# Strassen-Winograd products for the gate projections of two token mixers

### Which function is being tuned?

```python
def token_mixer(h, w_in, pool_w, pool_scale, rel_bias, lb, norm_g, w_branch, w_out):
    proj = h @ w_in
    (a, q, k, v, qi, ki, wi, hq, hf, hi, hg, gates) = jnp.split(proj, MIX_SPLITS, axis=-1)
    y_a = pool_mixer(a, pool_w, pool_scale)
    y_b = sparse_attention(...)
    y_c = hgrn2(hq, hf, hi, hg, lb, norm_g)
    g = jax.nn.sigmoid(gates.reshape(B, S, 3, D_MODEL))
    merged = (g[:, :, 0] * (y_a @ w_branch[:POOL_WIDTH])
              + g[:, :, 1] * (y_b @ w_branch[POOL_WIDTH:POOL_WIDTH + ATTN_WIDTH])
              + g[:, :, 2] * (y_c @ w_branch[POOL_WIDTH + ATTN_WIDTH:]))
    return merged @ w_out
```

### What does the change do?

Each gate block is now computed as a 2x2 block product, with 512 input features by two tiles of output features, and 128 tokens, as the quarters. Seven products (numbered 1, 5, 6, 2, 7, 3, 4 in the order in which they run) replace eight; each is eight 128x128 weight tiles against 128 token columns, and a block's products are split into a first part (1, 5, 6, 2) and a last part (7, 3, 4), which stand where the two units stood. VectorE makes four sums of the activations once in a mixer (`combine_mixer_h`). In each block GpSimd makes the sums of weights t1 and t2, and VectorE t3 and t4, of 128x1024 each. ScalarE copies product 1 out, VectorE adds the products together in seven sums of 128x256, and ScalarE applies the sigmoid to the sums. The sums t1, t2 and t4 lie in the ring that holds the weights of the modulation, so GpSimd starts no load of those from the end of the feed-forward part ahead of a mixer until the last gate product is done.

```diff
+        gate_first, gate_sum_2, gate_sum_2_5, gate_sum_3 = [proj[:, QI + i] for i in range(4)]
+        GATE_BLOCKS = 6
+        GATE_ORDER = (1, 5, 6, 2, 7, 3)
+        GATE_SUMS = ("sum_2", "sum_2_5", "c11", "sum_3", "c22", "c12", "c21")
...
+        def product_made(s, b, n):
+            if n == 4:
+                return s_unit, unit0[s, "gates"] + 2 * b + 2
+            return s_gate_product, len(GATE_ORDER) * (gate_blocks_before(s) + b) + GATE_ORDER.index(n) + 1
...
+        def gate_quarter(s, b, c, half):
+            return quarter((by_name[s, "gates"].first + b) % SLOTS, c, half)
+        def gate_sums(s, b):
+            t1, t2, t4 = [ada_ring[i][:].rearrange("p (u kf) -> p u kf", u=2) for i in range(3)]
+            return t1, t2, gate_quarter(s, b, 1, 0), t4
+        def mixer_h(i, k):
+            if i < 2:
+                return crow[:, 0, i * 512 + k * P:i * 512 + (k + 1) * P]
+            return proj[:, 21 + k // 2, k % 2 * P:k % 2 * P + P] if i == 2 else (proj[:, 23], sd[:])[k // 2][:, k % 2 * P:k % 2 * P + P]
...
+        def gate_bank(s, n):
+            place = {5: 0, 1: 1, 2: 1, 3: 1, 6: 2, 7: 2, 4: 2}[n]
+            return lin[(unit0[s, "branch"] + place) % NBANK][:, 0:T]
+        def gate_tiles(b, c, tt):
+            return big[:, 4 * b + c:4 * b + 4:2, tt * P:tt * P + P]
...
+            def most_before_mixer(s, f):
+                return ada_before(f + 1) if s + 1 < len(subs) and subs[s + 1] == "mix" else ADA_N * len(subs)
+            def combine_gates(s):
+                ph, before = by_name[s, "gates"], gate_blocks_before(s)
+                W = nc.gpsimd.tensor_tensor
+                used = ada_before(ffn_before(s))
+                ada_issue(used, used)
+                pool.wait_ge(s_ada_used, min(used, ADA_N * len(subs) - FIRST_GATE))
+                for b in range(GATE_BLOCKS):
+                    n, done = ph.first + b, before + b
+                    t1, t2 = gate_sums(s, b)[:2]
+                    b11, b12, b21, b22 = [gate_quarter(s, b, c, half) for half in range(2) for c in range(2)]
+                    pool.wait_ge(s_weights[n % SLOTS], (n // SLOTS + 1) * 16)
+                    if b:
+                        pool.wait_ge(*product_made(s, b - 1, 5))
+                    W(t1, b12, b11, ALU.subtract).then_inc(s_gate_weights, 1)
+                    pool.wait_ge(s_gate_weights, 4 * done + 1)
+                    if b:
+                        pool.wait_ge(*product_made(s, b - 1, 6))
+                    W(t2, b22, t1, ALU.subtract).then_inc(s_gate_weights, 1)
+                    pool.wait_ge(s_gate_weights, 4 * done + 4)
...
-                def gate_logits(m):
-                    take(ug + m, [(big[:, 2 * m:2 * m + 2], 0, 512, 0, P)])
+                before = gate_blocks_before(s)
+                def gate_keep(b):
+                    act.wait_ge(*product_made(s, b, 1))
+                    if b:
+                        act.wait_ge(s_gate_added, sums_made(before + b - 1, "c11"))
+                    A(gate_first, gate_bank(s, 1), ACT.Copy).then_inc(s_taken_by_act, 2)
+                def gate_sigmoid(b):
+                    act.wait_ge(s_gate_added, sums_made(before + b, "c21"))
+                    A(big[:, 4 * b:4 * b + 4], big[:, 4 * b:4 * b + 4], ACT.Sigmoid).then_inc(s_gate_sigmoid, 1)
...
+            def combine_mixer_h(s):
+                dve.wait_ge(s_h_ready, tiles_of_h_before(s + 1))
+                a11, a12, a21, a22 = [[quarter_of_h(half, tt)[:, 2 * n:2 * n + 2] for n in range(2)]
+                                      for tt in range(2) for half in range(2)]
+                s1, s2, s3, s4 = [mixer_h_halves(i) for i in range(4)]
+                for n in range(2):
+                    V.tensor_tensor(s1[n], a21[n], a22[n], ALU.add).then_inc(s_mixer_h_combined, 1)
+                    V.tensor_tensor(s3[n], a11[n], a21[n], ALU.subtract).then_inc(s_mixer_h_combined, 1)
+                dve.wait_ge(s_mixer_h_combined, nth(dve, s_mixer_h_combined, 4))
+                for n in range(2):
+                    V.tensor_tensor(s2[n], s1[n], a11[n], ALU.subtract).then_inc(s_mixer_h_combined, 1)
+                dve.wait_ge(s_mixer_h_combined, nth(dve, s_mixer_h_combined, 2))
+                for n in range(2):
+                    V.tensor_tensor(s4[n], a12[n], s2[n], ALU.subtract).then_inc(s_mixer_h_combined, 1)
+                nth(dve, s_mixer_h_combined, 2)
             def combine_twice(s, j):
...
+                def gate_added(dst, src, with_):
+                    V.tensor_tensor(dst, src, with_, ALU.add).then_inc(s_gate_added, 1)
+                def gate_last_weights(b):
+                    t1, t2, t3, t4 = gate_sums(s, b)
+                    b12, b21, b22 = gate_quarter(s, b, 1, 0), gate_quarter(s, b, 0, 1), gate_quarter(s, b, 1, 1)
+                    dve.wait_ge(s_gate_weights, 4 * (before + b) + 2)
+                    V.tensor_tensor(t3, b22, b12, ALU.subtract).then_inc(s_gate_weights, 1)
+                    if b:
+                        dve.wait_ge(*product_made(s, b - 1, 4))
+                    V.tensor_tensor(t4, b21, t2, ALU.subtract).then_inc(s_gate_weights, 1)
+                def gate_first_sums(b):
+                    gate_last_weights(b)
+                    dve.wait_ge(*product_made(s, b, 6))
+                    dve.wait_ge(*taken(unit0[s, "gates"] + 2 * b))
+                    gate_added(gate_sum_2, gate_bank(s, 6), gate_first)
+                    dve.wait_ge(s_gate_added, sums_made(before + b, "sum_2"))
+                    gate_added(gate_sum_2_5, gate_bank(s, 5), gate_sum_2)
+                    dve.wait_ge(*product_made(s, b, 2))
+                    gate_added(gate_tiles(b, 0, 0), by_unit(gate_bank(s, 2)), by_unit(gate_first))
+                def gate_last_sums(b):
+                    dve.wait_ge(*product_made(s, b, 7))
+                    gate_added(gate_sum_3, gate_bank(s, 7), gate_sum_2)
+                    dve.wait_ge(s_gate_added, sums_made(before + b, "sum_3"))
+                    gate_added(gate_tiles(b, 1, 1), by_unit(gate_bank(s, 5)), by_unit(gate_sum_3))
+                    dve.wait_ge(*product_made(s, b, 3))
+                    gate_added(gate_tiles(b, 1, 0), by_unit(gate_bank(s, 3)), by_unit(gate_sum_2_5))
+                    dve.wait_ge(*product_made(s, b, 4))
+                    gate_added(gate_tiles(b, 0, 1), by_unit(gate_bank(s, 4)), by_unit(gate_sum_3))
                 key, run, q_l, k_l = rec[:, 0:4], rec[:, 4:8], rec[:, 8:12], rec[:, 12:16]
                 q = proj[:, HQ:HQ + 4]
                 dve.wait_ge(s_mixer_tables_dma, 3 * 16)
...
@@ -1762,10 +1914,16 @@
                     else:
                         V.tensor_tensor(q_l, q, xc[:, 4:8], ALU.mult)
                         V.tensor_tensor(k_l, key, xc[:, 0:4], ALU.mult).then_inc(s_level_ready, 1)
+                    if n == 2:
+                        combine_mixer_h(s)
+                    if n == 6:
+                        gate_first_sums(0)
                     if n > 1:
                         add_level(n - 1)
+                    if n == 6:
+                        gate_last_sums(0)
                 add_level(6)
-
+                gate_first_sums(1)
...
@@ -1781,6 +1939,7 @@
                     V.tensor_tensor(lg, lg, sil[:, tt].unsqueeze(1).broadcast_to([P, AH, T]), ALU.add).then_inc(s_dve_chain, 1)
                     dve.wait_ge(s_dve_chain, nth(dve, s_dve_chain))
                     V.tensor_reduce(small[:, at:at + 4], lg, AX, ALU.max, negate=True).then_inc(s_logits_max, 1)
+                gate_last_sums(1)
                 for tt in range(TT):
                     lg, at = (att, xc)[tt][:, 0:4], 24 + 12 * tt
                     dve.wait_ge(s_logits_exp, nth(dve, s_logits_exp))
@@ -1789,24 +1948,33 @@
                     V.tensor_tensor(lg, lg, small[:, at + 8:at + 12].unsqueeze(2).broadcast_to([P, AH, T]),
                                     ALU.mult).then_inc(s_weights_ready, 1)
-
+                for b in (2, 3):
+                    gate_first_sums(b)
+                    gate_last_sums(b)
                 dve.wait_ge(s_recurrence_deviation, nth(dve, s_recurrence_deviation))
-                o, r = rec[:, 0:4], rec[:, 8:12]
-                V.reciprocal(r, r).then_inc(s_dve_chain, 1)
-                dve.wait_ge(s_dve_chain, nth(dve, s_dve_chain))
-                V.tensor_tensor(o, o, r, ALU.mult).then_inc(s_dve_chain, 1)
-                dve.wait_ge(s_dve_chain, nth(dve, s_dve_chain))
                 dve.wait_ge(s_silu_out_gate, nth(dve, s_silu_out_gate))
-                for a in range(HH):
-                    ins = V.scalar_tensor_tensor(o[:, a], o[:, a], col("hgrn_norm", l * HH + a), proj[:, HG + a],
-                                                 ALU.mult, ALU.mult)
+                for half in range(2):
+                    o, r = rec[:, 2 * half:2 * half + 2], rec[:, 8 + 2 * half:10 + 2 * half]
+                    V.reciprocal(r, r).then_inc(s_dve_chain, 1)
```

(149 more changed lines are left out.)

### Where does the old version spend its time?

One profiled execution on the slowest core, in us unless ns is written; L12 is line 12 of the kernel. 1 busy time (PEld: TensorE's weight loads), 2 busy tenths in 40 slices (PEclk: granted clock), 3 DMA queues, 4 the chain that ended last, 5 costly groups with the idle time before them and its releaser, 6 DMA issues.

```text
span 2102.6 us, 24040 instructions
## 1 busy us (share of the span) xinstructions
PE 2067.5 (98%) x9428; PEld 1673.4 (80%) x9428; DVE 1213.7 (58%) x2477; ACT 421.9 (20%) x805; POOL 597.8 (28%) x456
## 2 busy tenths in 40 slices
PE   7999999999999999999999999999999999999997
PEld 4877888688876888687788888588868868888865
DVE  6555577745666356746523567776676642345445
ACT  3334211022110111033240311031102323122101
POOL 0100266403753265300000066405650000003540
PEclk9999999999999999999999999999999999999998
DMA  9673476765767565752434466766574343435432
GB/s 379 252 270 120 191 280 261 274 254 216 294 244 291 205 235 195 286 185 100 161 120 160 152 231 270 286 228 254 220 272 179 140 160 121 160 132 188 150 135 75
DMA packets 61551, 437.85 MB, mean 208 GB/s; under 512 B 6976, under 2 KB 8768, under 8 KB 40448
## 3 DMA queue, kind: packets, MB, share of 16 engines
q1 hardware_dynamic: 28608, 317.82, 39.5%
q0 software_dynamic: 32256, 117.45, 15.6%
q10 hardware_dynamic: 576, 1.05, 0.1%
HBM read 434.20 MB, written 2.10 MB: 208 GB/s over the span
## 4 chain that ended last, share of the span: by engine, by line
PE 94%; DVE 3%; DMA 1%; issue 1%; POOL 1%; SPq 1%; ACT 0%; DVEq 0%; POOLq 0%; ACTq 0%
PE lin L1991 27%; PE small_ps L2137 18%; PE lin L2137 13%; PE small_ps L2202 6%; PE lin L2238 5%; PE lin L2202 5%; PE small_ps L1991 5%; PE lin L2472 3%; PE pstat L2114 1%; PE lin L2397 1%; PE small_ps L2491 1%; DMA rec<-in_ada_pe 1%; PE small_ps L2114 1%; PE lin L2351 1%; DVE proj L1183 1%; PE small_ps L2364 1%
## 5 line engine op out<-in xcount | busy, mean ns | idle before, releaser
L1991 PE MATMUL lin<-h,ring 128*128 128x256 f32 x1920 | 421.8, 381 | 4.4 <-ACT h L1030 2.4
L1991 PEld LDWEIGHTS lin<-h,ring 128*128 128x128 f32 x1920 | 363.7, 191 | 57.9 <-issue 8.2
L654 POOL TENSOR_TENSOR proj<-ring 128x1024 f32<-128x1024 f32 x51 | 120.1, 2355 | 864.4 <-PE lin L2137 690.1
L1136 DVE CUSTOM_DVE_ANT_0 ada_ring<-ada_ring,crow 128x1024 f32<-128x1024 f32 x224 | 265.5, 1219 | 33.9 <-DMA ada_ring<-in_ada 33.4
L639 POOL DMA_DIRECT2D ada_ring<-in_ada x224 | 121.3, 542 | 558.4 <-DVE sums L1136 523.9
L2137 PE MATMUL small_ps<-ring,h 128*128 128x256 f32 x864 | 195.5, 379 | 0.4
L2137 PEld LDWEIGHTS small_ps<-ring,h 128*128 128x128 f32 x864 | 163.9, 190 | 23.7 <-issue 1.5
L2137 PE MATMUL lin<-proj,sq 128*128 128x256 f32 x672 | 153.9, 379 | 0.0
L2137 PEld LDWEIGHTS lin<-proj,sq 128*128 128x128 f32 x672 | 127.7, 190 | 17.3
L1991 PE MATMUL lin<-rec,ring 128*128 128x258 f32 (+2 forms) x592 | 135.9, 380 | 0.0
L1991 PEld LDWEIGHTS lin<-rec,ring 128*128 128x128 f32 x592 | 112.2, 190 | 16.4
(11 more groups left out here) (465 smaller groups left out, 3013.3 us busy)
## 6 DMA issues: line engine op xcount, KB each, us to landing
ring<-in_w SPq DMA_DIRECT2D x66, 2048.0 KB, 8.4
ada_ring<-in_ada POOLq DMA_DIRECT2D x224, 512.0 KB, 5.9
ring<-in_w2a SPq DMA_DIRECT2D x30, 1536.0 KB, 7.7
ring<-in_gates SPq DMA_DIRECT2D x12, 2048.0 KB, 7.7
ring<-in_w2d SPq DMA_DIRECT2D x12, 1408.0 KB, 7.2
ring<-in_mproj SPq DMA_DIRECT2D x8, 2048.0 KB, 7.7
ring<-in_mtok SPq DMA_DIRECT2D x4, 2048.0 KB, 8.4
ring<-in_branch SPq DMA_DIRECT2D x4, 2048.0 KB, 7.6
```

What stands on the lines that cost most here:

```text
L654: W(combined_weights(j, 0), b12, b11, ALU.subtract).then_inc(s_weights_combined, 1)
L1136: V.tensor_tensor_reduce(w, w, crow[:, 0 if s < FIRST2 else 1], 1.0, 0.0, ALU.mult, ALU.add, sums[:, s % 3, b:b + 1]).then_inc(s_ada_used, 1)
L1991: ins = mm(dst, w[:, lo:lo + m], rhs(k), start=k == 0, stop=k == nk - 1)
```

### How fast was the old version?

| what | value |
|---|---|
| time, median of 3 runs (lowest to highest) | 2105.99 us (2104.12 to 2108.05) |
| span of the profiled execution | 2102.6 us |
| time of the profiled execution itself | not listed apart from its span |
| PE busy | 2067.5 us (98%) |
| DVE busy | 1213.7 us (58%) |
| ACT busy | 421.9 us (20%) |
| POOL busy | 597.8 us (28%) |
| mean granted TensorE clock | 0.997 of full |

### What was predicted before the run?

TensorE was taken to bound the kernel and the mixers. Seven products save 17.5 us, waits cost 19.4 in both mixers, so 2 us slower: 2108 us predicted, between 2098 and 2116.

### Did it help?

The edit cost 0.66% of the run time.

The changed kernel takes 2120.17 us (median of 4 runs, 2118.96 to 2121.36) against 2106.84 us before, a ratio of 1.0066 with a 95% interval of 1.0054 to 1.0078: slower by 13.3 us. The profiled execution has a span of 2119.6 us and took 2121.36 us.

The account below looks back on a forecast made before the run.

Parts of the forecast that it names:

- Seven products save 17.5 us: Gate blocks: a block of eight products takes 13.92 us, seven of 1.78 us make 12.46; twelve blocks give back 17.5 us.
- Two waits of 5.5 and 3.6 us: TensorE, each mixer: 5.5 us before product 7 of block 0, some 3.6 us before product 4 of block 1.
- A third, of 0.6 us before product 4 of block 0: TensorE, each mixer: product 4 of block 0 waits some 0.6 us behind VectorE's additions of level 5.
- a wait was priced as its length: TensorE in the mixers: waits counted as 9.7 us in each, 19.4 in both, with no term for the clock.
- that from block 2 on the weight sums fit under the products: Gate blocks from block 2 on: weight sums of GpSimd and VectorE fit under TensorE's products; no wait counted there.
- 19.4 us of waits against 17.5 saved: Both mixers: waits of 9.7 us in each against the saving of twelve gate blocks; 2 us slower.
- The way to the other side: VectorE reaches t3, t4 of block 0 and block 1's sum early enough to halve the waits: 2098 us; faster given 0.2.

### Why was the prediction wrong?

**The main cause.** The change made the kernel 13.3 us slower because, in each of the two mixers, TensorE waits for sums that VectorE makes late, and runs at half its clock behind the two longer waits. VectorE is late through the order of its own work and, in part, because GpSimd's sums hold it up. In the two profiles the mixers add 17.2 us. The waits come to 23.2 us and the low clock to 9.0 (what products behind a wait took over 1.79 us each), 32.2 together; the seven products, where nothing makes them wait, give back 14.3 us; 32.2 - 14.3 = 17.9, which is 0.7 more than was measured. With the same products, sums and copies in another order the kernel took 2089.65 us, 0.9913 of the kernel before (0.9897 to 0.9930). So the 30.5 us between the two come from the order and the waits, not from the work.

**Seven products save 17.5 us: right in kind, too large.** With that order and almost all waits gone, a mixer's stretch took 90.39 us against 97.53, which is 14.3 us in both. A product took 1.79 us to the next, as its instructions promised, but a block of seven took 12.68 us in the mean (90.39 us less 14.34 of other work there, by six) and not 12.46, since the estimate left out the hand-overs, and a block of eight took 13.87 in the mean and not 13.92. The medians of these two kernels differ by 17.7 us and their profiled spans by 13.7; what goes beyond the 14.3 is not in the mixers, and its cause stays open.

**Two waits of 5.5 and 3.6 us: right.** The prediction had TensorE wait before product 7 of block 0, for sums that VectorE makes behind the scalings of level 6, and before product 4 of block 1, for a sum behind the softmax preparation. These waits measured 5.41 and 3.4 us in each mixer, 17.6 in both. (By the prediction's own figures, 7.43 us less 3.6, the second would have been 3.8 and not 3.6.) A third, of 0.6 us before product 4 of block 0, was sized too small, though no wait shows there. That product started 0.06 us after VectorE had ended the sum it needs, as long after it as product 4 of block 1 did behind its wait. VectorE made that sum behind the additions of level 5, two of which took 1.23 and 2.00 us beside GpSimd's sums in place of 0.69. At full clock the products ahead of it would have ended some 2.2 us earlier, and TensorE would have waited for the sum. This is an estimate from these rows, and no run shows it by itself.

**The step that failed first: a wait was priced as its length.** The granted clock was 0.50 for 4.2 us behind the wait of 5.41 us, and 0.54 in the mean of 6.3 us behind the one of 3.4. The products there took 2.2 and 2.8 us longer in the first mixer and 2.5 and 1.5 in the second, 9.0 in all, where the sum had nothing and gave no reason for it. By the estimate above some 4.4 of the 9.0, behind the longer wait, would have been spent waiting for VectorE at full clock too; 4.6 are the clock's alone. A wait of 6.3 us put into the kernel before, with its eight products, lost another 1.9 and 2.7 us behind it, so it is the wait and not the kind of product. The Trainium skill, "TensorE: Matmul & The Clock Gate", section "HAM oscillation — how this bites in real kernels", describes a kernel whose TensorE waits for a transfer before each tile and starts each next tile at the lower clock; the trace agrees, with 3.58 us behind the wait of 3.4 us for a product that takes 1.78 elsewhere.

**The second step that failed: that from block 2 on the weight sums fit under the products.** They do in blocks 2 and 3. In blocks 4 and 5 VectorE also has the normalisation of the recurrence, which the sum priced nowhere: a reciprocal of 128x512 takes 3.34 us, twice, and a pair of operations of 0.88 us took 4.17 beside GpSimd. TensorE waited 1.5 and 1.1 us there, 5.6 in both mixers with the pauses around them. With the weight sums ahead of the reciprocals, beside two other moves of VectorE's work, these waits were gone.

Together the steps add up. The prediction had 19.4 us of waits against 17.5 saved, so mixers longer by 1.9 us; they were longer by 17.2. Of the 15.3 between the two, the clock alone makes 4.6, blocks 4 and 5 make 5.6, the third wait 3.2 (4.4 in place of 1.2) and the smaller saving 3.2; the first two waits take off 0.6, and the sum is 0.7 too large.

**The way to the other side.** The prediction named, as a chance within this kernel, that VectorE reaches these sums earlier, the waits halve and the time is 2098 us, some 8 us less than before. Taking either large wait away gave less at first. With VectorE's first sums of block 0 put ahead of the scalings, which took away the wait of 5.41 us, the kernel took 2117.88 us. With the sums of block 1 put between the two halves of the softmax preparation, which took away the wait of 3.4 us, it took 2121.15. Each time a wait turned up at the next hand-over: 2.43 us for a sum behind scalings that GpSimd held up, and 1.83 us for a copy behind ScalarE's exponentials and silu. With both moves, and the weight sums of blocks 4 and 5 ahead of the reciprocals, it took 2104.77 us, no different from before (0.9985 to 1.0005 of it). When GpSimd's sums of block 1 were also held back, and ScalarE's copy put ahead of a silu, the time fell to 2089.65. With GpSimd's sums cut down to almost nothing instead, and the copy left where it was, the kernel took 2096.34 us; the wait for the copy was still there.

### What carries over to other kernels?

Where an engine is busy without a gap, a scheme with fewer products is worth what it saves only if each sum is ready when its product's turn comes. Write down for every hand-over what the other engine does just ahead of it, all its slow operations included (here a reciprocal of 3.34 us), and what GpSimd does beside it. Price a wait of several microseconds on TensorE at its length plus the low clock behind it (a wait of 6.3 us, put into the kernel before, cost 8.2 us in one mixer and 9.0 in the other). When one wait is taken away, look at the next hand-over before the gain is counted. Here three moves of VectorE's work together only brought the kernel back to the time before; with one more of GpSimd's and one of ScalarE's it was 17.7 us faster.

### What did the runs show of the hardware?

VectorE's operations with two operands in SBUF did not run beside GpSimd's sums. In the kernel with VectorE's three moves and GpSimd at work, two scalings of 128x1024 took 2.23 and 3.36 us, each ending about 1.1 us after a sum of GpSimd; they took 1.22 each when GpSimd made next to nothing or ran later. 8.4 us of the kernel's time hung on GpSimd's sums. GpSimd lost time too: its second sum took 3.20 us there, where it takes 2.35 elsewhere. VectorE's sums with one operand in PSUM were not slowed: those of 128x256 took 0.41 or 0.42 us beside GpSimd as elsewhere. The Trainium skill, "SBUF — State Buffer", section "Who interferes with whom", states that a VectorE instruction with two SBUF inputs contends with a GpSimd instruction that reads SBUF, and that the ports they share are an exclusive lock; the trace agrees, with the 2.23 and 3.36 us above.

Behind the waits of 5.41 and 3.4 us TensorE's granted clock was 0.50 to 0.54 in both mixers. Behind waits of 1.8 to 2.5 us it fell in some cases: in the kernel with VectorE's three moves a wait of 2.43 us was followed by a product of 3.48 us in the first mixer and by one of 1.89 in the second. Behind the waits of 1.5 us and less that the timelines show, products kept the full clock.
